# Projecting the first two gate units ahead of the merge, between the steps of the Hyena and gMLP chains

### What is the reference?

```python
def merge_branches(a, b, m, p_gate, w_pa, w_pb, w_pc, w_out):
    ga, gb, gm = jnp.split(jax.nn.sigmoid(p_gate), N_BRANCH, axis=-1)
    y = ga * (a @ w_pa) + gb * (b @ w_pb) + gm * (m @ w_pc)
    return y @ w_out

def token_mixer(h, lp, rope, ctx_kv):
    L = h.shape[1]
    p = h @ lp['w_in']
...
    phy, pgm, pgt = p[..., OFF_HY:OFF_GM], p[..., OFF_GM:OFF_GT], p[..., OFF_GT:]
...
    b = hyena_branch(phy, lp['hy_conv_w'], lp['hy_conv_b'], filt, lp['hy_bias'])
    m = gmlp_branch(pgm, lp['gm_norm_g'], lp['gm_ws'], lp['gm_bs'])
    y = merge_branches(a, b, m, pgt, lp['w_pa'], lp['w_pb'], lp['w_pc'], lp['w_out'])
    return y, k, v
```

### What was edited?

The order of the units becomes `gt00, gt01, p0, gt02` instead of `p0, gt00, gt01, gt02`, and the mod units that stood behind `gt00` and `gt01` move behind `p0`, `gt02` and later ones. The eight chunks of `gt00` and `gt01` are projected into banks 6 and 7 between the steps of the chains, in both layers, and copied raw to SBUF; ScalarE takes their sigmoid from there in the merge. The splits of `p0` now stand inside the chains; those of the two units behind a branch unit stand after the first four evacuations of that branch unit on ScalarE and ahead of the gating on VectorE. `ahead` gives the units up to the next mix unit: the first two are split before a group's sigmoids, a third only after them.

```diff
-MIX_UNITS = ["q", "kv", "uq", "ukv", "hy0", "hy1", "hy2", "gm", "p0", "gt00", "gt01", "gt02",
+MIX_UNITS = ["q", "kv", "uq", "ukv", "hy0", "hy1", "hy2", "gm", "gt00", "gt01", "p0", "gt02",
              "p1", "gt10", "gt11", "gt12", "out0", "out1"]
...
     if l == 0:
-        early, behind = [], {9: (4,), 10: (5,), 11: (6,), 12: (7,), 13: (8,), 14: (9,), 15: (10, 11)}
+        early, behind = [], {10: (4,), 11: (5, 6), 12: (7,), 13: (8,), 14: (9,), 15: (10, 11)}
     else:
-        early, behind = [("mod", g) for g in range(4, 8)], {9: (8,), 10: (9,), 12: (10,), 13: (11,)}
+        early, behind = [("mod", g) for g in range(4, 8)], {10: (8,), 11: (9,), 13: (10,), 14: (11,)}
...
+def ahead(l, i):
+
+    a, b = SEQS[l].index(("mix", i)) + 1, SEQS[l].index(("mix", i + 1)) + 1
+    return range(a, min(a + 2, b)), range(min(a + 2, b), b)
...
+                def early_gate_project(g):
+
+                    slot = unit(8 + g // 4)
+                    if g < 2:
+                        pe.wait_ge(*after("gm_gelu", l, 3))
+                    else:
+                        pe.wait_ge(*after("early_gate_copied", l, g - 2))
+                    last = project(ps[6 + g % 2][:, 0:n], slot, 512, g % 4 * P, g % 4 * P + P, n)
...
                 gm_project(3)
-                for st in range(1, n // 256):
-                    y_back(st - 1)
-                    u_turn(st)
-                    u_spectrum(st)
+                early_gate_project(0)
+                if l == 0:
+                    y_back(0)
+                    u_turn(1)
+                early_gate_project(1)
+                if l == 0:
+                    u_spectrum(1)
                 gv_sums()
+                early_gate_project(2)
                 y_back(n // 256 - 1)
+                early_gate_project(3)
...
+                early_gate_project(4)
...
+                for g in range(5, 8):
+                    early_gate_project(g)
...
-                    s = unit(8 + 4 * half)
+                    s = unit((10, 12)[half])
...
-                    for b in range(3):
+                    for b in ((2,), (0, 1, 2))[half]:
                         s = unit(9 + 4 * half + b)
```

On ScalarE (VectorE's order is alike, with `split(l, 10)` after the last spectrum product and the splits behind `p0` or `p1` ahead of all gating):

```diff
+                    f(early_gate[:, g, 0:n], ps[6 + g % 2][:, 0:n], ACT.Copy).then_inc(*now("early_gate_copied", l, g))
...
+                    if st == n // 256 - 1:
+                        split(l, 10)
...
                             f(br[:, b, j, 0:n], ps[chunk % 4][:, 0:n], ACT.Copy).then_inc(*now("merge_evac", l, chunk))
                             chunk += 1
+                        if b == 0:
+                            for p in itertools.chain(*ahead(l, (10, 12)[half])):
+                                split_at(l, p)
                     for b in range(3):
-                        group = 9 + 4 * half + b
-                        for p in range(where(l, group) + 1, where(l, group + 1) + 1 - (half and b == 2)):
-                            split_at(l, p)
+                        early, group = half == 0 and b < 2, 9 + 4 * half + b
+                        if not early:
+                            for p in ahead(l, group)[0]:
+                                split_at(l, p)
                         for j in range(4):
...
+                            if early:
+                                act.wait_ge(*after("early_gate_copied", l, g))
+                                f(sig[:, g % 2, 0:n], early_gate[:, g, 0:n], ACT.Sigmoid).then_inc(*now("sig_ready", l, g))
+                                continue
...
-                    for p in range(*((where(l, 12) + 1, where(l, 13) + 1) if half == 0 else (where(l, 16), where(l, 17) + 1))):
-                        split_at(l, p)
+                        if not early:
+                            for p in ahead(l, group)[1]:
+                                split_at(l, p)
+                split(l, 17)
```

More of the change, by code:

```diff
@@ L1 @@
+import itertools
 from contextlib import ExitStack
@@ L192, in build @@
         ylo4, yhi4 = pair(44, 4), pair(0, 4)
+        early_gate = f32v(52, 68, n=8)
         lgT = kb(44, 46)
@@ L793, in gv_sums @@
                         mm(ps[0][:, 0:n], ones[:], gsq[:, c, 0:n], c == 0, c == 1).then_inc(*now("gv_sum", l, c))
+                def early_gate_project(g):
[5 more added lines that the diff above has]
+                    last = project(ps[6 + g % 2][:, 0:n], slot, 512, g % 4 * P, g % 4 * P + P, n)
+                    if g % 4 == 3:
+                        last.then_inc(s_used, 1)
+                    else:
+                        last.then_inc(*now("early_gate_mm", l, g))
                 gm_project(0)
@@ L849, in _ @@
                     mm(ps[4][0:1, 0:1], ones[:, 0:1], ones[:, 0:1], True, True).then_inc(s_used, 1)
-                    for g in BEHIND[l][8 + 4 * half]:
+                    for g in BEHIND[l][(10, 12)[half]]:
                         modulate(g)
-                    for b in range(3):
+                    for b in ((2,), (0, 1, 2))[half]:
                         s = unit(9 + 4 * half + b)
@@ L1260, in _, with early_gate_copy @@
                         split(l, 9)
+                def early_gate_copy(g):
+                    if g % 4 == 3:
+                        act.wait_ge(s_used, seq_unit(l, where(l, 8 + g // 4)) + 1)
+                    else:
+                        act.wait_ge(*after("early_gate_mm", l, g))
+                    f(early_gate[:, g, 0:n], ps[6 + g % 2][:, 0:n], ACT.Copy).then_inc(*now("early_gate_copied", l, g))
                 for st in range(n // 256):
@@ L1264, in _ @@
                     f(uR, ps[2][:, :].rearrange("p (c t) -> p c t", c=2), ACT.Copy).then_inc(*now("uR_copied", l, st))
+                    if st == 1:
+                        early_gate_copy(1)
                     act.wait_ge(*after("u_spec", l, st))
@@ L1276, in _ @@
                             f(gsq[:, c, 0:n], gl[:, 2 + c, 0:n], ACT.Square).then_inc(*now("gv_sq", l, c))
+                        early_gate_copy(0)
+                    if st == n // 256 - 1:
+                        split(l, 10)
                 act.wait_ge(*after("gv_sum", l, 1))
                 rsqrt([(grs[:, 0:n], ps[0][:, 0:n], 1.0 / GM, slice(None), now("gv_rsqrt", l))])
+                for g in range(2 if l == 0 else 1, 4):
+                    early_gate_copy(g)
                 for tc in range(n // P):
@@ L1281, in _ @@
                     f(vR[:, tc, :], ps[(1, 2)[tc % 2]][:, 0:256], ACT.Copy).then_inc(*now("vR_copied", l, tc))
+                for g in range(4, 8):
+                    early_gate_copy(g)
                 chunk = 0
@@ L1292, in _ @@
                             chunk += 1
+                        if b == 0:
+                            for p in itertools.chain(*ahead(l, (10, 12)[half])):
+                                split_at(l, p)
                     for b in range(3):
-                        group = 9 + 4 * half + b
-                        for p in range(where(l, group) + 1, where(l, group + 1) + 1 - (half and b == 2)):
-                            split_at(l, p)
+                        early, group = half == 0 and b < 2, 9 + 4 * half + b
+                        if not early:
+                            for p in ahead(l, group)[0]:
+                                split_at(l, p)
                         for j in range(4):
-                            act.wait_ge(*after("gate_mm", l, half, b, j))
                             g = half * 12 + b * 4 + j
@@ L1301, in _ @@
                                 act.wait_ge(*after("gated", l, g - 2))
+                            if early:
+                                act.wait_ge(*after("early_gate_copied", l, g))
+                                f(sig[:, g % 2, 0:n], early_gate[:, g, 0:n], ACT.Sigmoid).then_inc(*now("sig_ready", l, g))
+                                continue
+                            act.wait_ge(*after("gate_mm", l, half, b, j))
                             f(sig[:, g % 2, 0:n], ps[chunk % 4][:, 0:n], ACT.Sigmoid).then_inc(*now("merge_evac", l, chunk))
                             chunk += 1
-                    for p in range(*((where(l, 12) + 1, where(l, 13) + 1) if half == 0 else (where(l, 16), where(l, 17) + 1))):
-                        split_at(l, p)
+                        if not early:
+                            for p in ahead(l, group)[1]:
+                                split_at(l, p)
+                split(l, 17)
                 base = [landed(l, NSEQ + i)[1] for i in range(RING)]
@@ L1785, in _ @@
                     chunk += 12
+                    for p in itertools.chain(*ahead(l, (10, 12)[half])):
+                        split_at(l, p)
                     for b in range(3):
-                        group = 9 + 4 * half + b
-                        for p in range(where(l, group) + 1, where(l, group + 1) + 1 - (half and b == 2)):
-                            split_at(l, p)
+                        early, group = half == 0 and b < 2, 9 + 4 * half + b
+                        if not early:
```

(12 more changed lines are left out.)

### What did one profiled run look like?

How to read it: one execution, slowest core, us unless ns; L and a number is a source line. 1 busy time by engine, 2 the same in 40 slices (tenths; PEclk the granted TensorE clock), 3 DMA queues, 4 the chain that set the end, 5 groups by cost and what they waited for, 6 DMA issues and landing times.

```text
span 1806.8 us, 37831 instructions
## 1 busy us (share of the span) xinstructions
PE 1427.8 (79%) x16169; PEld 1052.6 (58%) x16170; DVE 1107.1 (61%) x1336; ACT 983.4 (54%) x1059; POOL 10.0 (1%) x20
## 2 busy tenths in 40 slices
PE   2597899899989588999996845968799856666664
PEld 1344555444444188999996423546677636666663
DVE  3534545337473576888883356455647657999972
ACT  2746443154540746888882246554445356888871
POOL 1000000000000000000000000000000000000000
PEclk9899899799999889999998856969889878888886
DMA  8311204025553015999991333222627604999980
GB/s 289 132 48 47 94 1 140 1 94 187 187 187 139 6 48 209 353 349 360 334 347 48 140 107 118 93 94 82 222 95 275 223 17 161 393 394 395 395 307 24
DMA packets 148557, 322.16 MB, mean 178 GB/s; under 512 B 4762, under 2 KB 16510, under 8 KB 148464
## 3 DMA queue, kind: packets, MB, share of 16 engines
q1 hardware_dynamic: 147296, 317.20, 48.8%
q0 software_dynamic: 1168, 3.61, 0.6%
HBM read 319.75 MB, written 1.05 MB: 178 GB/s over the span
## 4 chain that ended last, share of the span: by engine, by line
PE 58%; DVE 15%; ACT 12%; DMA 10%; issue 4%; DVEq 1%; SPq 0%; ACTq 0%
PE banks L478 57%; DMA stage<-in_moe_w_up 9%; DVE wlo L1455 9%; ACT whi L1056 6%; ACT arena L1056 5%; DVE arena L1455 3%; DMA stage<-in_w_mod 1%; DVE arena L1463 1%; ACT L1056 1%; ACT h L1056 1%; PE banks L1027 1%; DVE xT L1463 0%; DVEq L2013 0%; DVE arena L1459 0%; DVEq L2012 0%
## 5 line engine op out<-in xcount | busy, mean ns | idle before, releaser
L1455 DVE TENSOR_TENSOR wlo<-stage,whi 128x2048 bf16<-128x2048 f32 (+3 forms) x252 | 670.6, 2690 | 222.6 <-ACT whi L1056 222.6
L478 PE MATMUL banks<-arena,whi 128*128 128x144 bf16 (+3 forms) x6656 | 595.7, 227 | 125.4 <-DVE wlo L1455 104.7
L1056 ACT ACTIVATE whi<-stage 128x2048 bf16<-128x2048 f32 (+3 forms) x252 | 553.3, 2224 | 41.5 <-DMA stage<-in_moe_w_gate 18.4
L478 PEld LDWEIGHTS banks<-arena,whi 128*128 128x128 bf16 x6656 | 470.0, 103 | 168.2 <-issue 86.9
L478 PE MATMUL banks<-arena,wlo 128*128 128x144 bf16 (+3 forms) x3328 | 552.1, 227 | 0.0
L1056 ACT ACTIVATE arena<-banks 128x512 f32<-128x512 f32 (+4 forms) x355 | 180.3, 533 | 463.4 <-PE banks L478 413.9
L478 PEld LDWEIGHTS banks<-arena,wlo 128*128 128x128 bf16 x3328 | 333.2, 103 | 20.6 <-issue 3.9
L478 PE MATMUL banks<-arena 128*128 128x128 bf16 (+8 forms) x1544 | 256.7, 326 | 111.0 <-DVE arena L1459 33.7
L478 PE MATMUL banks<-h,whi 128*128 128x512 bf16 (+1 forms) x1248 | 302.1, 336 | 38.0 <-DVE h L1455 35.8
L478 PEld LDWEIGHTS banks<-arena 128*128 128x128 bf16 (+4 forms) x1544 | 163.0, 148 | 188.3 <-issue 71.3
L478 PE MATMUL banks<-h,wlo 128*128 128x512 bf16 (+1 forms) x624 | 209.3, 335 | 0.0
(11 more groups left out here) (147 smaller groups left out, 856.9 us busy)
## 6 DMA issues: line engine op xcount, KB each, us to landing
stage<-in_moe_w_gate SPq DMA_DIRECT2D x64, 1024.0 KB, 9.7
stage<-in_moe_w_up SPq DMA_DIRECT2D x64, 1024.0 KB, 7.7
stage<-in_moe_w_down SPq DMA_DIRECT2D x64, 1024.0 KB, 8.3
stage<-in_w_mod SPq DMA_DIRECT2D x24, 2048.0 KB, 8.6
stage<-in_w_in SPq DMA_DIRECT2D x14, 2048.0 KB, 8.0
stage<-in_w_out SPq DMA_DIRECT2D x4, 2048.0 KB, 9.2
stage<-in_w_in SPq DMA_DIRECT2D x6, 1024.0 KB, 5.2
stage<-in_w_pa SPq DMA_DIRECT2D x4, 1024.0 KB, 5.1
```

Of the source, the lines that this page charges most:

```text
L478: return nc.tensor.matmul(o, a, b, start=start, stop=stop)
L1056: return nc.scalar.activation(o, i, func, **kw)
L1455: return nc.vector.tensor_tensor(o, a, b, op)
```

### How long did it take before?

| | |
|---|---|
| median of three runs | 1802.49 us (1801.52 to 1803.36) |
| the profiled execution | 1808.8 us, its span 1806.8 us |
| busy over the span | TensorE 79%, VectorE 61%, ScalarE 54% |
| TensorE waits, layer 0, 303 to 358 us (end of the chains) | 5.9 us for VectorE, 2.8 us for ScalarE |
| granted TensorE clock, 324 to 334 us, 334 to 344 us, 364 to 374 us | 1.00, 0.51, 1.00 |
| TensorE waits, layer 0, 357 to 560 us (merge) | 5.2 us, one wait, for a low part |
| TensorE waits, layer 1, 1286 to 1322 us (chains) | 9.7 us for VectorE, of which 7.1 us is one wait; 1.9 us for ScalarE |
| TensorE waits, layer 1, 1322 to 1440 us (merge and output projection) | 9.6 us for low parts, the longest 8.3 us; 2.3 us for ScalarE |

### What was predicted before the run?

TensorE was taken to bound layer 0's merge and, with the splits, layer 1's. Layer 0: 3 + 3 + 11 + 2 = 19 lost against 6 + 3 won, 10 slower; layer 1 even or 1 slower: 1812 us, range 1798 to 1821.

### Did it help?

The changed kernel takes 1817.76 us (median; 1816.68 to 1819.11 over four runs) against 1802.01 us: 15.8 us slower by these two medians. Two executions among the experiments, of 4751 and 2043 us, lie far from all others of the same kernel, and no ratio counts them.

The account below looks back on a forecast made before the run.

Parts of the forecast that it names:

- What the chains win: Chains before the merge: eight projections moved into TensorE's waits win 6 us in layer 0 and 4 in layer 1.
- That the clock would fall all the same: Spatial products of layer 0: the half clock was expected to stay mostly, with 3 us allowed as won.
- Two splits behind four evacuations: Merge of layer 0: ScalarE's 7.1 us of splits against 5.2 us of cover stop TensorE about 3 us, plus restart, each half.
- The wait for `p1`: Merge of layer 0: p1's low part comes some 11 us after both mod units, plus 2 us at lowered clock.
- Layer 1: 4 us won, about 12 us of new waits in the first half, most of out0's 8.3 us gone: even or 1 slower.
- The size of the total: Whole kernel: 1812 us, 10 slower in layer 0 and even or 1 slower in layer 1; chance of slower 0.68.

### Why was the prediction right?

The forecast was 1812 us, 10 slower in layer 0 and even or 1 slower in layer 1; measured were 1817.8 us, and by the traces 11.4 and 0.8 us slower in the two layers. Direction and mechanism held; the total came out larger than the sum, one loss of clock was left out of it, and in layer 1 two terms were off and made up for each other.

**The main cause.** The change fills the idle time of TensorE in the Hyena and gMLP chains, and loses more in the merge, because the splits of the next weight units stand in the wrong places in ScalarE's and VectorE's queues. In layer 0 TensorE's waits shrank by 6.3 us in the chains and grew by 17.3 us in the merge, 11.2 of them for the low part of `p1` and 6.0 for ScalarE behind its two splits. With both places put right (ScalarE's two splits ahead of the first branch evacuation, and one mod unit less between `gt02` and `p1`) the same early projections gave 1798.1 us, 0.996 of the time before (0.9946 to 0.9974), where the change gave 1.0072.

**What the chains win: forecast 6 us of waits and 3 us of clock in layer 0.** Right. With the gate projections placed between the steps, TensorE's waits there went from 8.7 to 2.4 us, and the fourth branch chunk was evacuated 99.87 us after the first copy of `u` (394.89 less 295.02) against 68.38 before (365.61 less 297.23): 31.5 us more for 41.4 us of moved projections (eight of 5.18), so 9.9 won. With the same projections in one block behind the chains, layer 0 was 12.1 us longer than in the change.

**That the clock would fall all the same.** Right. Before, the granted clock was at half from 334 to 358 us; after, from 357.4 us, again while TensorE was busy without a stop on the narrow spatial products, until about 4 us into the wide projections that follow. These rows show the fall and the return, before and then after:

```profile
333.70 0.43 PE L478 MATMUL banks<-bs,ones 1*64 1x128 f32 x2
334.06 0.57 PE L478 MATMUL banks<-ws,arena 128*64 128x128 f32 x2
...
352.11 1.01 PE L478 MATMUL banks<-arena,whi 128*128 128x512 bf16 x2 [3.30 <-DVE arena L1455]
...
358.03 0.42 PE L478 MATMUL banks<-arena,wlo 128*128 128x512 bf16 x1
```

```profile
357.02 0.43 PE L486 MATMUL banks<-ws,arena 128*64 128x128 f32 x2
357.38 0.68 PE L486 MATMUL banks<-bs,ones 1*64 1x128 f32 x2
...
367.88 1.06 PE L486 MATMUL banks<-h,whi 128*128 128x512 bf16 x2
...
369.16 1.06 PE L486 MATMUL banks<-h,whi 128*128 128x512 bf16 x2
...
371.38 0.59 PE L486 MATMUL banks<-h,whi 128*128 128x512 bf16 x2
...
375.92 0.38 PE L486 MATMUL banks<-h,whi 128*128 128x512 bf16 x1
```

This time it fell 6 us into the spatial products, where before it fell after 3 us, and no idle time lay inside the lowered stretch: TensorE worked some 13.5 us at half clock against 20.5 before (23.8 us less the wait of 3.3 us in it). That is 3.5 us won if half of such time is lost, and 3.0 us by the pitch of the products, since the narrow ones follow each other at 0.62 instead of 0.36 us and the wide ones at twice the time. The three products of one wide weight tile take 1.28 us at half clock (367.88 to 369.16), 427 ns each, and 21 products take 4.54 us after it (371.38 to 375.92), 216 ns each. The Trainium skill, TensorE: Matmul & The Clock Gate, section "Wait — 56ns, not 53.3ns?", has 426.7 and 215.7 ns for 512 columns at the two clocks; the trace agrees.

**Two splits behind four evacuations: forecast 3 us in each half of layer 0.** Right: 3.0 and 3.0 us. Branch chunks arrive every 1.3 us into four banks, so 5.2 us are covered, while the splits take 7.1 and the evacuations around them 1.1. What the sum left out is the clock behind the second of these stops: it was granted at 0.50 from 467 to 469 us and at 0.75 from 469 to 471 us, which cost 1.6 us; behind the first it stayed at 1.00. With the two splits moved ahead of the first evacuation, where the chunks take 2.6 us each, both waits vanished, layer 0 became 7.3 us shorter and the kernel took 0.9995 of the time before.

**The wait for `p1`: forecast 11 us, and 2 for the clock.** Right: 11.2 us, with the half clock until some 4 us after TensorE went on at 445.6 us, which costs 2. Two causes add up in it: as the third unit behind `gt02` its high part can only be written once `gt02` is used, and its low part stands behind the four outputs in VectorE's queue. With one mod unit less in between, that wait went and one of 5.3 us came at `gt12`, where only the first cause acts; so the slot accounts for about 5 of the 11 us and VectorE's queue for the other 6. The trace of the change says the same: the high part was ready at 436.2 us, and VectorE began the low part at 441.1 us, 4.9 us later; another 1.1 us went because ScalarE's last gate chunk waited for VectorE before the high part could start. By the traces layer 0 gained 7.3 us from the shorter order. Its timed runs alone, from 1808 to 1822 us, don't show this; with ScalarE's splits moved as well, it lowered the median from 1806.1 to 1798.1 us.

**Layer 1: forecast 4 us won in the chains, 12 us of new waits in the first half of the merge, most of the 8.3 us wait for `out0` gone, in all even or 1 slower.** Right in the sum, +0.8 us, and in part by luck. In the chains 3.5 us went (4.5 of short waits before, 1.0 after). In the merge the waits went from 11.6 to 17.0 us. In the first half, up to the start of `p1`, they are 8.7 us, where 3.3 stood before, so the new ones are about 5 us against the 12 forecast; 5.1 of the 8.7 us are one wait, that of the fifth branch chunk for the pair of splits. Another 4.9 us came in the second half, which the forecast had left out, and 3.5 us for VectorE's outputs stand where the 8.3 us wait for `out0` was.

**The size of the total.** The forecast was 9.5 us slower; the medians give 15.8, the ratio 13, and the interval starts at 8.6. The traces put 12.2 us into the changed parts, 11.4 of them into layer 0 against 10 forecast; the 1.6 us of clock behind ScalarE's second stop is of the size of that difference. What lies between 12.2 and 15.8 us no trace shows. It is of the size of the scatter: the unchanged parts differ by about 2 us between the two traces, and the median of the kernel before was 1802.0 us in 4 runs and 1804.6 us in 23 others.

### What carries over to other kernels?

Work moved into a gap is won only if what it shifted still arrives in time: follow each buffer of a ring (when its slot frees, which split comes next, what stands ahead of that split in each engine's own queue) past the place of the change. Put long preparations where the consumer's backlog is deepest: 7.1 us of splits cost nothing ahead of four chunks of 2.6 us, and 3.0 us each time ahead of chunks of 1.3 us, with four banks in both cases. And when an interleaving measures slower, take the trace apart before undoing it: here two edits of a few lines turned 1.0072 into 0.996.

### What was not expected of the hardware?

TensorE's granted clock fell to half in both kernels while the engine was busy without a stop: before, 3 us into the spatial products, after a stretch with idle gaps; after, 6 us into them, behind more than 5 us of dense projection. With the projections in one block behind the chains it fell 0.7 us into them, behind a stretch of 10 us in which TensorE was busy for 5.67 us. It stayed at half through the rest of them, up to 18 us, and came back some 4 to 6 us into wide bf16 products. The spatial products are float32 with 64 columns of weights, half of them with a single row, and the busy share does not show the difference: the stretch 340 to 350 us with the block of projections behind the chains reads 10.00 us busy at 0.50. What about these products lets the clock fall, and how much the idle gaps ahead of them have to do with it, was not tried. The Trainium skill, TensorE: Matmul & The Clock Gate, section "What's actually happening", lists two states of the clock that one will see, 1.2 and 2.4 GHz; the stretches agree, since those wholly within one state read 0.50 or 1.00 and the ones between cross a change.
